# Moving the z and dt projections ahead of a group loop, and rows through DRAM, in an eight-core encoder step

## The chip, the cores and the metric

The kernel runs on all 8 cores of one Trainium2 chip. The time is the device time of the slowest core in microseconds (us). The cores exchange nothing: seven of them take 74 tokens each of the prompt of 512, the eighth takes the 32 tokens of the sample, and each carries as many tokens before its own as the recurrence and the attention window need. Every core reads all weights, in float32.

## What is computed

One layer of a hybrid encoder, for two request groups (D = 1024):

```python
mod = silu(c) @ w_ada + b_ada                  # shift1, scale1, gate1, shift2, scale2, gate2
hn = rmsnorm(x, norm_mix_pre) * (1 + sc1) + sh1
z, xbc, dt, q, k, v, gates = split(hn @ w_in)  # 2048, 4096, 32, 1024, 256, 256, 2048 columns
xbc = silu(conv4(xbc)); dt = softplus(dt + bias)
y_ssm = ssd_scan(xs * dt, dt * A, Bm, Cm, h0) + xs * d       # 8 groups of 4 heads
y_ssm = grouped_rmsnorm(y_ssm * silu(z)) * ssm_norm
y_att = window_attention(rope(q), rope(k), v, sinks)
merged = sigmoid(g_ssm) * (y_ssm @ w_ssm_out) + sigmoid(g_att) * (y_att @ w_att_out)
x = x + gate1 * rmsnorm(merged @ w_out, norm_mix_post)
hn = rmsnorm(x, norm_ffn_pre) * (1 + sc2) + sh2
g, u = split(hn @ w_ffn_in); g = conv3(g)
x = x + gate2 * rmsnorm((silu(g) * u) @ w_ffn_out, norm_ffn_post)
```

Within a chunk the scan weighs each pair of tokens s <= t with exp of the sum of `dt * A` over the tokens after s up to t: the decay sums.

## The kernel before, in words

The program is written by hand for the five engines, each with its own list of instructions, tied by semaphores; nothing reorders them. A window of 576 columns (`COLS`) of x is held transposed in `x_win`; the last 128 tokens (`own`, of which 96 are used) are those whose outputs count.

**Weights** come as one stream (`STREAM`) of pieces of [128, 2048] (1024 KB; some are shorter) over SyncE's queue into a ring of 8 slots (`raw_w`), later 12 (`raw_more`). `load_piece` requests a piece when the one that used the slot before has been read. Kinds: `ada` (modulation), `w` (keys/values, then x, B and C of the scan), `o` (all that is projected for the own tokens only).

**Own tokens** are projected by `deep_unit` and `pair_unit`: stationary tiles of 32 tokens, four abreast in the columns of the array, so that one piece is 12 matmuls; the results stand in three PSUM banks, and a fourth chunk of them in 32-partition quarters of the same banks.

**Window tokens** are projected by `weights_by_tokens` and `tokens_by_weights`: the weight is split into a high part (`split_hi`, ScalarE) and a rest (`split_lo`, VectorE), and three matmuls at the fast float32r rate make one product. Three split buffers (`SPLITS`) go round.

**Stages.** The head: four modulation blocks (`ada_piece`), the norm of x, query and C columns (`QC_O`, 8 units), dt (24 matmuls, L1292), keys and values (4 splits, 96 matmuls, L375 to L377). Then the loop over 8 groups: three projections X0, X1, B of 24 matmuls each (L386 to L388); between them the turning, the decay sums, the state and the scores of the group before (G = g - 1); then the transpose of C (L1433), two modulation pieces (L422), and z of the group: 8 matmuls against [128, 256] on the whole array (L1445), in two halves, with `outputs` and `turn_probs` of group G between them and `values` behind. The attention pair of group G goes scores, maxima (VectorE), exponentials (ScalarE), inverse sums (VectorE), probabilities (ScalarE, L698), `turn_probs` (L1404), copy (L703), `values` (L1413). The tail: branch gates, `w_att_out`, `w_ssm_out`, `w_out`, norm, the channel mixer, all by own tokens. Between the `w_ssm_out` units the modulation rows are spread over the partitions by 8 matmuls (`spread`, L1490) and copied (`rows`, L797).

A projection of the loop goes into one of three banks by its number (`bank`, `start_proj`); ScalarE empties them in order (`take`, `take_conv`).

## Time and profile before

| | us |
|---|---|
| runs shown, median (lowest to highest) | 559.27 (558.56 to 559.97) |
| profiled execution, its own time | 539.54 |
| its span, slowest core (all cores 534.9 to 537.7) | 537.7 |
| busy: TensorE / weight loads / VectorE / ScalarE / GpSimd | 484.3 / 302.1 / 260.9 / 198.1 / 33.5 |
| chain that ended last: TensorE / DMA / VectorE / ScalarE | 82% / 11% / 3% / 2% |
| moved: 124.59 MB, mean | 232 GB/s |

The page names engines PE (TensorE), PEld (its weight loads), DVE (VectorE), ACT (ScalarE), POOL (GpSimd) and SP (SyncE, which only issues transfers). A float32 matmul stands as two records. Busy shares are averages over stages with different limits, so each stage is read by itself. Times in a timeline count from the start of the span. In rows of a timeline the brackets say how long the engine stood idle before the row, and what ended that. "PEclk" is the granted TensorE clock as a share of 2.4 GHz; 0.5 is the lower level of 1.2 GHz.

### The profile page before, as it was taken

Reading aid. Unit: us, or ns where it says so; the run is one execution under the profiler, and the core shown is the slowest. Engines: PE = TensorE matmul, PEld = TensorE weight load, DVE = VectorE, ACT = ScalarE, POOL = GpSimd, SP = SyncE. Lnnn points to the kernel's source line nnn. Section 1 sums busy time; section 2 is a strip of 40 time slices with the busy share of each in tenths; the row PEclk is TensorE's granted clock in tenths of the full one; section 3 lists DMA queues with packets and bytes.
Section 4 is the critical chain, followed back from the end, with each engine's and each line's share of the span. In section 5 each row is a group of like instructions: output and inputs, shape, how many; then the busy total and the mean of one; then the engine's idle time right before and its main releaser. Section 6 shows DMA issues by size and latency. Waiting matters only on the chain.

```text
span 537.7 us, 9416 instructions; the slowest of 8 cores (534.9 to 537.7 us)
## 1 busy us (share of the span) xinstructions
PE 484.3 (90%) x3908; PEld 302.1 (56%) x3908; DVE 260.9 (49%) x541; ACT 198.1 (37%) x436; POOL 33.5 (6%) x46
## 2 busy tenths in 40 slices
PE   2267799599999999999999999999998879999993
PEld 0102257487878787878878787544544533334562
DVE  0367252647776766777776766533102120444423
ACT  1407052355463636445463634224022220223221
POOL 1000200201111110201111110100000000000000
PEclk9978999699999999999999999999998989999998
DMA  8999999516555381908365463999999959999900
GB/s 234 342 333 312 334 316 319 188 53 202 170 177 196 114 258 50 304 20 274 99 200 172 154 179 100 321 333 343 341 343 331 325 191 298 319 308 341 340 9 26
DMA packets 23330, 124.59 MB, mean 232 GB/s; under 512 B 3916, under 2 KB 7116, under 8 KB 10232
## 3 DMA queue, kind: packets, MB, share of 16 engines
q1 hardware_dynamic: 20960, 122.47, 69.8%
q10 hardware_dynamic: 2328, 1.52, 1.1%
q8 instruction: 31, 0.51, 0.4%
q14 instruction: 11, 0.09, 0.1%
HBM read 122.27 MB, written 1.71 MB: 231 GB/s over the span
## 4 chain that ended last, share of the span: by engine, by line
PE 82%; DMA 11%; DVE 3%; ACT 2%; SPq 1%; issue 1%; DVEq 0%; ACTq 0%
PE psum L397 29%; PE psum L386 9%; PE psum L388 8%; PE psum L387 8%; DMA raw_w<-in_ada 5%; DMA raw_w<-in_o 5%; PE psum L1445 5%; PE psum L422 3%; PE psum L1377 3%; PE psum L1359 2%; PE psum L1490 1%; PE psum L1386 1%; PE psum L1396 1%; PE psum L1566 1%; PE psum L1292 1%; PE psum L377 1%
## 5 line engine op out<-in xcount | busy, mean ns | idle before, releaser
L386 PE MATMUL psum<-hp_hi,w_hi 128*128 128x512 f32 x192 | 77.7, 405 | 7.0 <-ACT unseen_r L642 7.0
L388 PE MATMUL psum<-hp_hi,w_lo 128*128 128x512 f32 x192 | 75.9, 395 | 0.0
L387 PE MATMUL psum<-hp_lo,w_hi 128*128 128x512 f32 x192 | 75.9, 395 | 0.0
L990 DVE SCALAR_TENSOR_TENSOR cv<-raw_c,cpar,cv 128x512 f32<-128x512 f32 x72 | 60.4, 839 | 2.5
L422 PE MATMUL psum<-raw_w,c_pad 128*32 128x512 f32 x192 | 29.7, 699 | 24.5 <-DMA raw_w<-in_ada 24.5
L386 PEld LDWEIGHTS psum<-hp_hi,w_hi 128*128 128x128 f32 x192 | 36.7, 191 | 14.6 <-issue 7.1
L388 PEld LDWEIGHTS psum<-hp_hi,w_lo 128*128 128x128 f32 x192 | 36.7, 191 | 8.0
L387 PEld LDWEIGHTS psum<-hp_lo,w_hi 128*128 128x128 f32 x192 | 36.8, 192 | 7.0
L397 PE MATMUL psum<-raw_w,hn 128*32 128x512 f32 (+1 forms) x384 | 39.8, 567 | 0.0
L357 DVE TENSOR_TENSOR w_lo<-raw_w,w_hi 128x1024 fp32r<-128x1024 f32 x28 | 34.5, 1240 | 5.9 <-ACT w_hi L349 5.6
L349 ACT ACTIVATE w_hi<-raw_w 128x1024 fp32r<-128x1024 f32 x28 | 28.5, 1049 | 20.3 <-DMA raw_w<-in_w 17.3
L1445 PE MATMUL psum<-raw_w,own 128*128 128x256 f32 x128 | 30.9, 386 | 0.0
L676 ACT ACTIVATE th<-cv 128x512 f32<-128x512 f32 x24 | 15.2, 634 | 42.5 <-DVE cv L990 42.5
L422 PEld LDWEIGHTS psum<-raw_w,c_pad 128*32 128x32 f32 x192 | 5.1, 117 | 41.5 <-DMA raw_w<-in_ada 26.2
L1445 PEld LDWEIGHTS psum<-raw_w,own 128*128 128x128 f32 x128 | 23.1, 190 | 9.2 <-ACT cv L666 6.7
L397 PE MATMUL psum<-raw_w,x_win 128*32 128x512 f32 x192 | 22.9, 628 | 5.0 <-DMA raw_w<-in_o 2.9
L397 PEld LDWEIGHTS psum<-raw_w,hn 128*32 128x32 f32 x384 | 12.1, 110 | 24.6 <-issue 24.5
L1015 DVE TENSOR_TENSOR x_w<-psum,w_end 128x512 f32<-128x512 f32 x16 | 10.3, 686 | 31.8 <-PE psum L1369 31.8
L565 ACT ACTIVATE raw_c<-psum 128x512 f32<-128x512 f32 x24 | 14.4, 600 | 27.5 <-PE psum L388 27.5
L547 POOL TENSOR_TENSOR mod<-mod,part 128x512 f32<-128x512 f32 x8 | 13.2, 1646 | 146.9 <-ACT part L565 146.9
L681 ACT ACTIVATE b_tok<-psum 128x512 f32<-128x512 f32 x8 | 4.8, 600 | 38.8 <-PE psum L1369 38.8
L666 ACT ACTIVATE cv<-psum,cpar 128x512 f32<-128x512 f32 x24 | 19.0, 790 | 0.0
(264 smaller groups left out, 754.5 us busy)
## 6 DMA issues: line engine op xcount, KB each, us to landing
raw_w<-in_o SPq DMA_DIRECT2D x51, 1024.0 KB, 15.4
raw_w<-in_ada SPq DMA_DIRECT2D x23, 1024.0 KB, 8.5
raw_more<-in_o SPq DMA_DIRECT2D x16, 1024.0 KB, 14.2
raw_w<-in_w SPq DMA_DIRECT2D x10, 1024.0 KB, 5.0
raw_w<-in_w SPq DMA_DIRECT2D x8, 512.0 KB, 6.6
raw_more<-in_o SPq DMA_DIRECT2D x4, 768.0 KB, 10.4
raw_w<-in_o SPq DMA_DIRECT2D x4, 768.0 KB, 8.4
x_win<-in_x SPq DMA_DIRECT2D x2, 1152.0 KB, 15.8
```

The lines of the kernel that those rows point to most:

```text
L349: act.activation(w_hi[s % SPLITS][:], raw, ACT.Copy).then_inc(w_hi_done, 1)
L357: dve.tensor_tensor(w_lo[s % SPLITS][:], raw, w_hi[s % SPLITS][:].bitcast(F32), ALU.subtract).then_inc(w_lo_done, 1)
L386: pe.matmul(bank(p), wh, hp_hi[:, k, 0:WIN], start=k == 0, stop=False)
L387: pe.matmul(bank(p), wh, hp_lo[:, k, 0:WIN], start=False, stop=False)
L388: mm = pe.matmul(bank(p), wl, hp_hi[:, k, 0:WIN], start=False, stop=k == KB - 1)
L397: mm = pe.matmul(psum[OQ * q:OQ * (q + 1), banks[r], 0:width], x[:, k, OQ * rows_of:OQ * (rows_of + 1)], raw[:, at + width * chunk:at + wi ...
L422: mm = pe.matmul(out[32 * q:32 * q + 32, :], c_pad[:, 4 * u + q, 31 - j:63 - j], raw_of(("ada", m))[:, ADA_W * q:ADA_W * (q + 1)], start=f ...
L666: act.activation(out[:, 0:length], bank(p)[:, end - length:end], ACT.Identity, bias=cpar[:, t, TAPS:TAPS + 1], scale=cpar[:, t, TAPS - 1:T ...
L676: act.activation(th[n % 2][:, 0:length], out[:, 0:length], ACT.Tanh).then_inc(conv_tanh, 1)
L990: ins = dve.scalar_tensor_tensor(out=out[:, 0:length], in0=raw[:, a + k:a + k + length], scalar=cpar[:, t, k:k + 1], in1=out[:, 0:length], ...
L1377: mm = pe.matmul(psum[:, 3, a:a + GC], b_tok[:, P * n:P * (n + 1)], x_w[:, n, :], start=n in (0, TT - 1), stop=n >= TT - 2)
L1445: mm = pe.matmul(bank(p + 5)[:, 0:GC], own[:, k, :], raw_of(("o", Z_O + g))[:, GC * k:GC * (k + 1)], start=k == 0, stop=k == KB - 1)
```

## The change

- z is no longer projected in the loop but ahead of it, for the own tokens, by 8 `deep_unit`s behind query and C; its copies and the product with its sigmoid go into `y` right there (`take_z`, `gate_z`), and the scan's output is multiplied into it later.
- dt is projected by 8 plain float32 matmuls four abreast; the copy is summed over the four quarters while it is turned, by `fold`.
- The key/value projection comes behind z and uses other banks.
- The decay sums are made by two matmuls with one strict mask (`gt_r`) in place of five; the pairs s > t are masked in a small product (`cb`).
- In the loop the outputs and turned probabilities of G stand between the two modulation pieces.
- The modulation rows are folded by one matmul, written to a DRAM scratch and read back into all partitions by one DMA on SyncE's queue.
- x is requested behind the first modulation piece; the ten small constants go by SyncE's queue behind the query pieces.
- ScalarE loads the square root's table ahead of the squares.

```diff
-GATE_O = Z_O + GROUPS
+GATE_O = Z_O + KB
...
-STREAM = [("ada", n) for n in range(2 * FIRST)] + [("o", QC_O + n) for n in range(KB)] + [("w", n) for n in range(G_W)]
+STREAM = [("ada", n) for n in range(2 * FIRST)] + [("o", QC_O + n) for n in range(2 * KB)] + [("w", n) for n in range(G_W)]
 for _g in range(GROUPS):
     STREAM += [("w", G_W + 2 * _g + n) for n in range(2)] + [("ada", 2 * (FIRST + _g) + n) for n in range(2)]
-    STREAM += [("o", Z_O + _g)]
 STREAM += [("o", n) for n in range(GATE_O, O_UNITS)]
...
-                for m in range(2):
-                    load_piece(sp, m)
+                load_piece(sp, 0)
                 for n in range(2):
                     sp.dma_start(x_win[:, 4 * n:4 * n + 4], i["x"][:, 4 * n:4 * n + 4]).then_inc(in_x[n], 16)
-                for m in range(2, PLACE["w", G_W] + RAW):
+                for m in range(1, 2 * FIRST):
                     load_piece(sp, m)
-                    if m == 2 * FIRST - 1:
-                        sp.dma_start(col_mask[:], i["col_mask"]).then_inc(in_mask, 16)
-                    if m == 2 * FIRST:
-                        sp.dma_start(wdt_raw, i["w_dt"]).then_inc(in_wdt, 16)
+                sp.dma_start(col_mask[:], i["col_mask"]).then_inc(in_mask, 16)
+                sp.dma_start(wdt[:], i["w_dt"]).then_inc(in_wdt, 16)
+                for m in range(2 * FIRST, 2 * FIRST + RAW):
+                    load_piece(sp, m)
+                for name in smalls:
+                    sp.dma_start(smalls[name][:], i[name]).then_inc(in_const, 16)
+                for m in range(2 * FIRST + RAW, PLACE["w", G_W] + RAW):
+                    load_piece(sp, m)
                 nxt = PLACE["w", G_W] + RAW
                 for g in range(GROUPS):
...
+                while nxt < PLACE["o", SSM_O + 4] + SLOTS:
+                    load_piece(sp, nxt)
+                    nxt += 1
+                sp.wait_ge(rows_set, 1)
+                sp.dma_start(scratch, mod_rows[FIRST:BLOCKS]).then_inc(rows_kept, 16)
+                sp.wait_ge(rows_kept, 16)
+                spread = scratch.rearrange("j n -> (j n)").unsqueeze(0).to_broadcast((P, 4 * D))
+                sp.dma_start(rows[:].rearrange("p r n -> p (r n)"), spread).then_inc(in_rows, 16)
                 while nxt < len(STREAM):
...
-                act.wait_ge(in_wdt, 16)
-                act.activation(wdt_hi[:], wdt_raw, ACT.Copy).then_inc(wdt_hi_done, 1)
                 for s in range(SPLITS):
                     split_hi(act, s)
                 act.wait_ge(in_const, 16 * CONSTS)
                 act.activation(ident_r[:], ident[:], ACT.Copy)
-                act.activation(later_r[:], mask_gt[:, Q0:], ACT.Copy, scale=-1e30)
-                act.activation(ones_r[:], ones[:], ACT.Copy)
-                act.activation(neg_r[:], mask_le[:], ACT.Copy, scale=-1.0)
+                act.activation(gt_r[:], mask_gt[:], ACT.Copy)
                 act.activation(a_exp[:], heads[:, 1, :], ACT.Exp).then_inc(a_ready, 1)
-                act.wait_ge(own_used, KB)
+                act.wait_ge(dt_done, 1)
...
+                act.activation(dt_rows, psum[:, 4, :], ACT.Copy).then_inc(dt_read, 1)
+                for bank_, dst, rest in ((5, q_sb[:, 0:512], 0), (7, c_tok[:, 0:512], 2)):
+                    act.activation(dst, psum[:, bank_, :], ACT.Copy).then_inc(qc_act, 1)
+                    act.activation(c_tok[OQ * (rest + 1):OQ * (rest + 2), 512:], psum[0:OQ, bank_, :], ACT.Copy).then_inc(qc_act, 1)
...
-                act.wait_ge(dt_done, 1)
-                act.activation(dt_rows, psum[0:HEADS, 4, :], ACT.Copy).then_inc(dt_read, 1)
-                split_hi(act, G_S)
-                for n in range(KT):
-                    take(KV_P + n, w_used, KV_S + 4, k_sb[:, n, :]).then_inc(proj_free, 1)
...
                 act.wait_ge(in_early, 16 * 2)
                 act.activation(unseen_r[:], key_mask, ACT.Copy).then_inc(masks_ready, 1)
+                def take_z(c):
+                    if c == 2:
+                        act.wait_ge(z_ready, 1)
+                    act.activation(th[c % 2][:], psum[:, LO_BANKS[c], :], ACT.Tanh, scale=0.5)
+                    r = slice(OQ * (c + 1), OQ * (c + 2))
+                    act.activation(z_rest_th[r, :], psum[0:OQ, LO_BANKS[c], :], ACT.Tanh, scale=0.5)
+                    act.activation(y[r, 1536:], psum[0:OQ, LO_BANKS[c], :], ACT.Copy).then_inc(z_read, 1)
+                act.wait_ge(own_used, 2 * KB)
+                take_z(0)
+                split_hi(act, SPLITS)
+                take_z(1)
+                take_z(2)
+                split_hi(act, G_S)
+                split_hi(act, G_S + 1)
+                act.wait_ge(w_used, KV_S + 4)
+                for n in range(KT):
+                    act.activation(k_sb[:, n, :], psum[:, HI_BANKS[n], :], ACT.Copy).then_inc(kv_read, 1)
+                split_hi(act, G_S + 2)
                 act.wait_ge(halved, 2)
...
-                    take(p + 5, own_used, Z_O + g + 1, z_s[g % 2][:], GC, ACT.Tanh, 0.5)
-                    if g >= 1:
-                        act.wait_ge(z_gated, g)
-                    act.activation(z_c[:], bank(p + 5)[:, 0:GC], ACT.Copy).then_inc(proj_free, 1)
...
+                act.activation(rs[:, GROUPS + 3:GROUPS + 4], eps_c[:], ACT.Sqrt)
                 squares(FIN_O, HI_BANKS, GROUPS, o_squared, o_moved)
                 root(o_summed, GROUPS, GROUPS, o_root)
...
+                def gate_z(c):
+                    dve.wait_ge(z_read, c + 1)
+                    dve.scalar_tensor_tensor(out=y[:, 512 * c:512 * c + 512], in0=th[c % 2][:], scalar=1.0,
+                                             in1=psum[:, LO_BANKS[c], :], op0=ALU.add, op1=ALU.mult).then_inc(z_ready, 1)
...
+                    dve.tensor_tensor(cb[:], psum[:, 7, 0:QT], mask_le[:, Q0:], ALU.mult).then_inc(cb_ready, 1)
+                    dve.wait_ge(cb_ready, G + 1)
                     dve.wait_ge(dec_exp, G + 1)
-                    dve.tensor_tensor(dec[:, :, Q0:], dec[:, :, Q0:], repeat_mid(psum[:, 7, 0:QT], HPG), ALU.mult).then_inc(dec_ready, 1)
+                    dve.tensor_tensor(dec[:, :, Q0:], dec[:, :, Q0:], repeat_mid(cb[:], HPG), ALU.mult).then_inc(dec_ready, 1)
...
+                dve.wait_ge(in_norm, 16)
+                dve.wait_ge(row_done, 1)
+                dve.scalar_tensor_tensor(out=mod_rows[:], in0=psum[0:HEADS, 6, :], scalar=fold[0:HEADS, HEADS:], in1=norm_rows[:],
+                                         op0=ALU.add, op1=ALU.mult).then_inc(rows_set, 1)
...
-                pe.wait_ge(wdt_lo_done, 1)
+                pe.wait_ge(in_wdt, 16)
                 for k in range(KB):
-                    pe.wait_ge(h_lo, k + 1)
-                    for n, (wp, hp) in enumerate(((wdt_hi, hp_hi), (wdt_hi, hp_lo), (wdt_lo, hp_hi))):
-                        mm = pe.matmul(psum[0:HEADS, 4, :], wp[:, k, :], hp[:, k, 0:WIN], start=k == 0 and n == 0,
-                                       stop=k == KB - 1 and n == 2)
+                    q = k % 4
+                    mm = pe.matmul(psum[HEADS * q:HEADS * (q + 1), 4, :], wdt[:, k, :], x_win[:, k, 0:WIN], start=k < 4, stop=k >= 4)
                 mm.then_inc(dt_done, 1)
+                pe.wait_ge(own_kept, 1)
+                for k in range(KB):
+                    deep_unit(pe, Z_O + k, own_rows, k, 512, LO_BANKS, KB)
+                    if k == 2:
+                        pe.wait_ge(dt_read, 1)
+                        for n in range(TT):
+                            mm = pe.matmul(psum[:, 3, HEADS * n:HEADS * (n + 1)], dt_rows[:, P * n:P * (n + 1)], fold[:, 0:HEADS],
+                                           start=True, stop=True)
+                        mm.then_inc(dt_turned, 1)
+                pe.wait_ge(qc_act, 4)
+                pe.wait_ge(qc_dve, 2)
...
-                pe.wait_ge(dt_read, 1)
-                for n in range(TT):
-                    mm = pe.transpose(psum[:, 3, HEADS * n:HEADS * (n + 1)], dt_rows[:, P * n:P * (n + 1)], ident[0:HEADS, 0:HEADS])
-                mm.then_inc(dt_turned, 1)
                 pe.wait_ge(halved, 2)
                 pe.wait_ge(const_set, 7)
-                pe.wait_ge(halved, 2)
-                pe.wait_ge(masks_ready, 1)
...
-                    hs = slice(HPG * G, HPG * (G + 1))
-                    pe.matmul(sums, ones_r[:], m_hi[:], start=True, stop=False)
-                    pe.matmul(sums, ones_r[:], m_lo[:], start=False, stop=False)
-                    pe.matmul(sums, neg_r[:], bcast(da_hi[:, hs], QT), start=False, stop=False)
-                    pe.matmul(sums, neg_r[:], bcast(da_lo[:, hs], QT), start=False, stop=False)
-                    pe.matmul(sums, ident_r[:], repeat_mid(later_r[:], HPG), start=False, stop=True)
+                    pe.matmul(sums, gt_r[:], m_hi[:], start=True, stop=False)
+                    pe.matmul(sums, gt_r[:], m_lo[:], start=False, stop=True)
...
+                pe.wait_ge(z_ready, OWN_G)
                 for g in range(GROUPS):
                     G, p, s = g - 1, G_P + PER_GROUP * g, G_S + 3 * g
                     weights_by_tokens(pe, p, s)
...
                     start_proj(pe, p + 3)
                     pe.transpose(bank(p + 3)[:, 0:P], c_tok[:, P * g:P * (g + 1)], ident[:]).then_inc(c_turned, 1)
                     start_proj(pe, p + 4)
-                    for u in range(2):
-                        ada_piece(pe, 2 * (FIRST + g) + u, bank(p + 4), u == 0, u == 1)
-                    start_proj(pe, p + 5)
-                    wait_piece(pe, ("o", Z_O + g))
-                    if g == 0:
-                        pe.wait_ge(own_kept, 1)
-                    for k in range(KB):
-                        if k == KB // 2 and G >= 0:
-                            outputs(G)
-                            turn_probs(G)
-                        mm = pe.matmul(bank(p + 5)[:, 0:GC], own[:, k, :], raw_of(("o", Z_O + g))[:, GC * k:GC * (k + 1)],
-                                       start=k == 0, stop=k == KB - 1)
-                    mm.then_inc(own_used, 1)
+                    ada_piece(pe, 2 * (FIRST + g), bank(p + 4), True, False)
+                    if G >= 0:
+                        outputs(G)
+                        turn_probs(G)
+                    ada_piece(pe, 2 * (FIRST + g) + 1, bank(p + 4), False, True)
...
-                def spread(first, n):
-                    for j in range(first, first + n):
-                        if j >= 3:
-                            pe.wait_ge(row_ready, j - 2)
-                        pick = fold[:, FIRST + j:FIRST + j + 1].to_broadcast((P, P))
-                        pe.matmul(psum[:, ROW_BANKS[j], :], pick, mod[:], start=True, stop=True).then_inc(row_done, 1)
+                def fold_rows():
+                    pe.wait_ge(mod_added, GROUPS)
+                    pe.matmul(psum[0:HEADS, 6, :], fold[:, 0:HEADS], mod[:], start=True, stop=True).then_inc(row_done, 1)
...
-                    if u == 2:
-                        pe.wait_ge(mod_normed, 1)
+                    if u == 1:
                         pe.wait_ge(att_mixed, 2)
-                        spread(0, 3)
-                    if u == 4:
-                        spread(3, 3)
-                    if u == 6:
-                        spread(6, 2)
...
+                pe.wait_ge(in_rows, 16)
```

Three places show how the order moves. First the head. ScalarE, after: `dec` is the copy of dt (`dt_read`), `w_hi` the splits of the key/value weights, whose pieces are `landed0` and `landed1`.

```order
L349 ACTIVATE w_hi<-raw_w 128x1024 [waits landed0] x2
L349 ACTIVATE w_hi<-raw_w 128x1024 [waits landed1]
L621 ACTIVATE ident_r<-ident 128x128 [waits in_const]
L622 ACTIVATE gt_r<-mask_gt 128x128
L623 ACT_TABLE_LOAD
L623 ACTIVATE a_exp<-heads 128x32
L628 ACTIVATE dec<-psum 128x512 [waits h_lo,own_kept,dt_done]
L630 ACTIVATE q_sb<-psum 128x512
```

TensorE at the same place, after: dt, the first three z units, the turning of dt, the fourth.

```order
L1307 MATMUL psum<-x_win,wdt 32x512 [waits in_wdt]
L1307 MATMUL psum<-x_win,wdt 32x512 x7
L397 MATMUL psum<-raw_w,own 32x512 [waits landed0,own_kept]
...
L397 MATMUL psum<-raw_w,own 32x512 [waits landed1]
...
L397 MATMUL psum<-raw_w,own 32x512 [waits landed2]
...
L1315 MATMUL psum<-fold,dec 128x32 [waits dt_read]
L1315 MATMUL psum<-fold,dec 128x32 x3
L397 MATMUL psum<-raw_w,own 32x512 [waits landed3]
```

Before, no z stood here, and the turning of dt came behind the whole key/value projection. The slot names repeat: z uses `landed0` to `landed7`, and the key/value pieces come into slots 0 and 1 after it.

Second the round of a group, on TensorE, from the transpose of C to the values; before:

```order
L1433 MATMUL psum<-ident,c_tok 128x128 [waits proj_free]
L422 MATMUL psum<-raw_w,c_pad 32x512 [waits landed6,proj_free]
...
L422 MATMUL psum<-raw_w,c_pad 32x512 [waits landed7]
...
L1445 MATMUL psum<-raw_w,own 128x256 [waits landed0,proj_free]
...
L1393 MATMUL psum<-s,cv_c 128x256 [waits s0_ready]
L1396 MATMUL psum<-x_dt,dec 128x64 [waits dec_ready]
...
L1404 MATMUL psum<-ident,pr 128x128 [waits probs_ready]
...
L1445 MATMUL psum<-raw_w,own 128x256 x4
L1413 MATMUL psum<-p_t,k_sb 64x80 [waits dec_ready,p_t_read]
```

and after:

```order
L1448 MATMUL psum<-ident,c_tok 128x128 [waits proj_free]
L422 MATMUL psum<-raw_w,c_pad 32x512 [waits landed4,proj_free]
...
L1407 MATMUL psum<-s,cv_c 128x256 [waits s0_ready]
L1410 MATMUL psum<-x_dt,dec 128x64 [waits dec_ready]
...
L1418 MATMUL psum<-ident,pr 128x128 [waits probs_ready]
...
L422 MATMUL psum<-raw_w,c_pad 32x512 [waits landed5]
...
L1427 MATMUL psum<-p_t,k_sb 64x80 [waits dec_ready,p_t_read]
```

Both halves of z are gone, and one modulation piece went behind the turned probabilities. ScalarE's order in the round is as it was, without the two z copies: B's projection, exponentials, probabilities, C, the modulation piece's copy, the copy of the turned probabilities.

Third, SyncE in the tail, after: the two transfers of the rows stand in line with the weight pieces.

```order
L323 DMA raw_w<-in_o 128x2048 [waits own_used] x7
L508 DMA scratch_rows<-mod_rows 8x512 [waits rows_set]
L511 DMA rows<-scratch_rows 128x4096 [waits rows_kept]
L323 DMA raw_w<-in_o 128x2048 [waits own_used]
L323 DMA raw_more<-in_o 128x2048 [waits own_used] x4
```

Before, nothing stood between the pieces here.

## Rows read from the trace of the kernel before

**Rows 1.** Windows of the head and the loop: us, busy by engine, PEclk, DMA share, GB/s.

```profile
0.00:100.24 100.24, 62.89 (x369) 26.62 (x369) 43.02 (x78) 35.59 (x54) 6.15 (x15) 0.93 0.93 305
100.24:339.64 239.40, 238.99 (x1300) 187.76 (x1300) 164.42 (x316) 114.68 (x268) 26.38 (x28) 0.99 0.52 164
```

**Rows 2.** Timeline of TensorE in the head: start, us, instruction, count, idle before.

```profile
70.78 0.42 PE L1292 MATMUL psum<-hp_hi,wdt_hi 128*32 128x512 f32 x1
...
92.80 0.43 PE L1307 MATMUL psum<-ident,dec 32*128 32x32 f32 x4
100.24 0.77 PE L386 MATMUL psum<-hp_hi,w_hi 128*128 128x512 f32 x1 [7.00 <-ACT unseen_r L642]
```

**Rows 3.** Timeline of ScalarE in the head.

```profile
71.27 2.01 ACT L349 ACTIVATE w_hi<-raw_w 128x1024 fp32r<-128x1024 f32 x2 [16.03 <-DMA raw_w<-in_w]
74.60 1.06 ACT L349 ACTIVATE w_hi<-raw_w 128x1024 fp32r<-128x1024 f32 x1 [1.31 <-DMA raw_w<-in_w]
...
77.86 0.58 ACT L626 ACTIVATE q_sb<-psum 128x512 f32<-128x512 f32 x1
```

**Rows 4.** Windows of the head: late query pieces, key/value projection, first 6 us of the loop.

```profile
54.00:74.60 20.60, 17.74 (x145) 5.75 (x138) 5.08 (x9) 3.01 (x4) 3.93 (x4) 1.00 0.99 331
...
76.30:92.80 16.50, 16.50 (x73) 13.36 (x73) 6.26 (x12) 6.49 (x10) 0.00 (x0) 1.00 0.99 327
...
100.20:106.30 6.10, 6.06 (x15) 4.80 (x16) 3.19 (x5) 0.00 (x0) 3.32 (x5) 0.51 0.52 181
```

**Rows 5.** Timeline of SyncE: issue of the key/value pieces and the two behind them.

```profile
49.41 8.05 SPq L323 DMA_DIRECT2D raw_w<-in_w  x4
```

**Rows 6.** Instructions of L1433: duration min/median/max in ns, first and last start.

```profile
L1433 PE MATMUL psum<-ident,c_tok x8: 270/270/270, 123.0 to 331.0; 128*128 128x128 f32 x8
```

**Rows 7.** Timeline of TensorE in one round of the loop.

```profile
210.61 0.27 PE L1433 MATMUL psum<-ident,c_tok 128*128 128x128 f32 x1
210.81 1.92 PE L422 MATMUL psum<-raw_w,c_pad 128*32 128x512 f32 x16
...
214.50 0.59 PE L1393 MATMUL psum<-s,cv_c 128*128 128x256 f32 x2
...
215.77 0.82 PE L1404 MATMUL psum<-ident,pr 128*128 128x128 f32 x6
216.43 1.89 PE L1445 MATMUL psum<-raw_w,own 128*128 128x256 f32 x8
218.25 0.64 PE L1413 MATMUL psum<-p_t,k_sb 128*64 128x80 f32 x12
...
226.01 0.30 PE L1365 MATMUL psum<-da_hi,neg_r 128*128 128x320 f32 x1
...
226.43 0.34 PE L1369 MATMUL psum<-cv_c,cv 128*128 128x80 f32 x2
```

**Rows 8.** Timelines of ScalarE and VectorE in the same round.

```profile
213.85 1.12 ACT L698 ACTIVATE pr<-pr,stat 128x384 f32<-128x384 f32 x2 [0.43 <-DVE stat L1056]
...
216.63 0.57 ACT L703 ACTIVATE p_t<-psum 128x480 f32<-128x480 f32 x1 [0.68 <-PE psum L1404]
...
226.81 1.29 DVE L1015 TENSOR_TENSOR x_w<-psum,w_end 128x512 f32<-128x512 f32 x2 [3.51 <-PE psum L1369]
```

**Rows 9.** Timeline of TensorE in the tail: first two gate units, end of the output projection.

```profile
339.64 5.36 PE L397 MATMUL psum<-raw_w,own 128*32 128x512 f32 x48 [0.41 <-ACT z_c L760]
...
426.47 2.05 PE L1542 MATMUL psum<-own_mask,rows 128*128 128x128 f32 x16
```

**Rows 10.** Groups of TensorE by line from 389 to 411 us: busy, mean ns, idle.

```profile
L1490 PE MATMUL psum<-mod,fold 128*128 128x512 f32 x16 | 7.7, 612 | 0.0
```

**Rows 11.** Timeline of ScalarE behind the output projection.

```profile
428.57 1.28 ACT L818 ACT_TABLE_LOAD   x1
```

**Rows 12.** DMA issues of two windows: engine, count, KB, us to landing.

```profile
raw_w<-in_o SPq DMA_DIRECT2D x1, 1024.0 KB, 16.9
...
out_ffn<-g_last SPq DMA_DIRECT2D x1, 22.0 KB, 1.7
```

197 lines of the change are left out of this document (91 added, 106 removed).

## The prediction, made before the change was run

> **What bounds the kernel now.** I read the page first (busy shares, then the chain that ended last, 82% TensorE), then the windows of its three stretches, then TensorE's timeline and, at each place that the change touches, the timelines of the engines that release it. In the head, up to 100.24 us, transfers set the pace: TensorE is busy 62.89 of 100.24 us at a DMA share of 0.93 and 305 GB/s. In the group loop TensorE is busy 238.99 of 239.40 us with a DMA share of 0.52 [rows 1]. So bytes are dear in the head and TensorE time is dear in the loop; this change moves 8 MB of z weights (8 pieces of 1024 KB) from the second into the first. What the reader is to see is the price at each end.
>
> **The head.** TensorE starts dt at 70.78, right behind the query/C projection, ends the key/value projection at 92.8, and after 7.00 us of waiting for `unseen_r` starts the loop at 100.24 [rows 2]. ScalarE waits 16.03 us for the first key/value weights (71.27) and then 1.31 us for the second (74.60) [rows 3]: both landed just then, in a stretch of DMA share 0.99 and 331 GB/s [rows 4]. Their issues stand in the queue from 49.41 on [rows 5], and they land in the order of issue.
>
> In the new order these two pieces are issued behind the eight z pieces. 8 x 1.049 MB at 331 GB/s are 25.3 us, so the second is there at 74.6 + 25.3 = 99.9. ScalarE's program still has the three splits of these weights, then `ident_r`, `gt_r` and `a_exp`, **ahead** of the copy of dt (`dt_read`), and TensorE has a wait for `dt_read` behind the third of the eight z units. From the split at 74.60 to the first copy behind these conversions (77.86) it took 3.26 us [rows 3]; two small conversions fewer make it 2.9, the copy itself is 0.6: `dt_read` at 103.4. The first three z units have landed by about 78, and with 1.8 for dt and 2.68 per unit (two units took 5.36 [rows 9]) they are done near 81. So TensorE stands some 22 us with z3 to z7 already in their buffers or landing. Queued behind it: five z units, the key/value projection, the loop; VectorE and SyncE wait with it (the next slots come free by z units).
>
> From 103.4: turning dt 0.5, five units 13.4, key/value 16.5 [rows 4]. After a wait of 7.00 us the granted clock was 0.51 (the 1.2 GHz level) for 6.1 us [rows 2, 4]; I add the 3.0 that this cost, between 0 and 6. The loop starts at 103.4 + 0.5 + 13.4 + 3.0 + 16.5 = 136.8: **+36.6**. The 7.00 us wait is gone with this, since masks, dt and the queries are done during the wait and the key rotation is covered by the first two projections; the slow start of the loop goes too: -3.0.
>
> The Trainium skill (DMA: Bandwidth & Descriptors, Specifications) gives 358 GB/s as what HBM grants one core; by that figure, an estimate, the eight pieces would take 23.4 us and the head would end 1.9 us earlier. The 331 GB/s of the same stretch decides.
>
> The other edits of the head: dt as 8 plain matmuls four abreast for 24 (from 70.78 to the 76.3 of [rows 4], 5.5 us) saves under 4 us that now lie in front of a z piece still on its way: 0. x requested one piece earlier: all bytes up to the last modulation piece stay the same, and that piece starts the chain: 0. The ten small constants go from ScalarE's queue to SyncE's, behind the query weights: the same bytes before the key/value pieces, 0 (bounds -1 and +1). The z copies (three per bank, 0.6 each like the copy at 77.86) and gatings stand beside the key/value projection: 5.4 us of ScalarE beside 16.5 of TensorE, with one weight split between them that TensorE needs only 12 us after z: 0. The Trainium skill (TensorEngine Tiling (Array Packing), Performance Considerations) speaks against the packing here: it speeds TensorE but not the emptying of PSUM, which may become the bottleneck. By that rule 5.4 us more would be paid; these rows give the copies a cover three times as long.
>
> **The loop.** A group is a round from one `c_tok` transpose to the next: 8 of them, from 123.0 to 331.0, 29.7 us each [rows 6]. z costs two halves of 1.82 (216.43 to 218.25), 3.65; the three matmuls of the decay sums that go took 226.01 to 226.43, 0.42 [rows 7]. That is 4.1 per group, 32 in all, if nothing else is late. But z was also the cover of two waits, and the rows show how thin it is. In the round of 210.61 the probabilities are written from 213.85 to 214.97, 4.36 after its start, and TensorE asks for them at 215.77, after the transpose, two modulation pieces, half of z and the outputs (1.27) [rows 7, 8]. In the new order only one modulation piece (two took 1.92, so 0.96) stands there: TensorE asks at 0.20 + 0.96 + 1.27 = 2.4 and gets them at 3.9 and 4.4. Their time hangs on ScalarE, which first takes B's projection (ready only at the round's start), then does exponentials, a VectorE reciprocal and the scaling: nothing of it moves. Wait: 1.6. Then the second modulation piece follows the turned probabilities, and ScalarE's copy of it (0.60) stands **ahead** of the copy of those probabilities (0.57 [rows 8]), for which the values wait: 1.2 more. So the round gets from start to values' end in 7.5 us, where it took 8.3 (218.25 + 0.64 - 210.61), and with the 0.42 it falls by 1.2 and not by 4.1. VectorE has 3.51 us of idle time before its next `x_w` [rows 8]; it loses the gating and gains a small multiply (`cb`): 0 either way.
>
> The first round has no probabilities: -4.1. Six rounds at -1.2: -7.2. From the last transpose to the gates: -1.2. Bounds: all waits hidden, -4.1 in each, 20 less; each wait twice as long, 8 more.
>
> **The tail.** Sixteen records of the row spread go, 7.7 us, and one matmul of that kind (two records, 0.96) comes [rows 10]: -6.7. The last decay sum -0.4. The table load of 1.28 at 428.57, in the chain between the squares and the root [rows 11], is made beforehand: -1.3. In exchange the rows travel: SyncE writes them to DRAM behind the pieces then queued (16.9 from issue to landing at this place), waits, and only then requests 2 MB for 128 partitions, which VectorE needs when the output projection ends (426.47 [rows 9]). The write is requested when the fourth w_ssm_out unit is used, near 53 us after the first gate unit; with a queue of 15 to 17, 2 for the way (1.7 for a store on an empty queue [rows 12]) and 6.3 for 2.1 MB at 331 GB/s the rows are there 78 to 81 after it; the output projection ends at 86.8 (426.47 - 339.64) - 7.1 = 79.7. I take +1.0 (0 to 8, if the same 16 KB is read slower 128 times). SyncE issues no piece meanwhile: about 10 us of transfers are lost, but 12 buffers stand ahead of TensorE: 0.
>
> **Sum:** 36.6 - 3.0 - 4.1 - 7.2 - 1.2 - 6.7 - 0.4 - 1.3 + 1.0 = +13.7. The profiled execution took 539.54 (span 537.7), so 553.2, or x1.0253. The runs shown have a median of 559.27, 3.7% above the profiled one; the ratio carries over: 559.27 x 1.0253 = **573.4**.
>
> **Rivals.**
> 1. *The pause behind the third z unit doesn't come*: `dt_read` would have to be released before the key/value weights land. Then key/value starts when its own weights are split (71.27 + 25.3 + 2.4 = 99.0), the loop at 115.5, 21.3 us earlier: 531.9, or 551.3 in the runs. Against it: the order on ScalarE. With rival 2 also true, 511.6, or 530: faster.
> 2. *The two waits in the round stay hidden*, and the loop keeps its 4.1 per group: 553.2 - 20.3 = 532.9, or 552.4, not slower than before. It is the value of one round that decides: from 1.6 instead of 1.2 on, seven times, the result falls under +2%, from 3.2 on under no change. For it: VectorE and ScalarE have idle time. Against it: ScalarE's order, in which B's projection comes first.
> 3. *A cost comes on top*: the rows' way through DRAM 8 instead of 1, or the waits of the rounds half as long again (8 more), or z's nine copies of 0.6 bare in front of key/value (5.4): 558.6 to 561.2, or 579 to 582. For it: each is one wait in series with TensorE. Against it: the covers counted above.
> 4. *The change doesn't fill what it is laid into*: TensorE idles 37 us of the head, and z's 21 us would fit there if bytes didn't set its pace. That is rival 1 at its best; the DMA share of 0.99 [rows 4] speaks against it.
>
> **Numbers.** Forecast (566 to 580): 0.60. Rival 1 alone 0.09, rival 2 alone or in large part 0.15, both 0.05; rival 3 0.11. Rival 4 has no share of its own. A measurement of this kernel tells about 2% from no change, 548 to 570.5. Slower: rival 3 and the forecast, less the fifth of its case that lies below 570.5: 0.59. Within 2%: that fifth, rival 1 alone and most of rival 2: 0.34. Faster: 0.07, both rivals and the end of rival 2. Range 555 to 583: it leaves out the case with both savings and the far end of rival 3.
>
> **What would show it.** TensorE idle 20 to 24 us near 81 to 104 with ScalarE's `dec` copy as the releaser; loop start near 137; rounds of 28.9, with waits of 1.6 before the `pr` transposes and 1.2 before the values; no table load at the root; `mix<-rows` just behind the rows' landing. A loop start near 116 or rounds of 26 would make the prediction wrong.

## The result, and where the time went

| | before | changed |
|---|---|---|
| runs, median (lowest to highest), us | 558.91 (540.83 to 620.93), 10 runs | 578.9 (561.7 to 581.34), 11 runs |
| ratio, 95% interval | | 1.0395 (1.0336 to 1.0454) |
| profiled execution, its own time | 539.54 | 562.55 |
| its span, slowest core | 537.7 | 560.8 |

The change makes the kernel 4% slower. The medians hold executions in which some cores had long stretches of a lower granted clock; the ratio leaves them out, for both kernels, and stands on 540.83 to 543.22 before (4 runs) and 561.7 to 567.0 after (4 runs). The profiled execution took 23.0 us more; the forecast was 13.7 more. The chain of the changed kernel has less TensorE (70% for 82%) and more DMA (16% for 11%), and the rows' two transfers stand in it (section 4 of its page, shares by engine and by line):

```profile
PE 70%; DMA 16%; ACT 5%; SPq 5%; DVE 2%; issue 2%; DVEq 0%; ACTq 0%
PE psum L397 27%; PE psum L386 8%; PE psum L388 8%; PE psum L387 8%; DMA raw_w<-in_ada 6%; DMA raw_w<-in_w 4%; SPq L470 4%; DMA scratch_rows<-mod_rows 3%; PE psum L1391 2%; PE psum L422 2%; PE psum L1377 2%; DMA rows<-scratch_rows 2%; DMA raw_w<-in_o 2%; PE psum L1418 1%; ACT pr L711 1%
```

**The head.** TensorE's timeline of the changed kernel, core 5 (the slowest), from the end of the query columns on; columns are start, length, engine, line, operation, idle time before it and its releaser:

```profile
68.31 1.93 PE L1307 MATMUL psum<-x_win,wdt 128*32 128x512 f32 x16
72.53 9.63 PE L397 MATMUL psum<-raw_w,own 128*32 128x512 f32 x72 [2.29 <-DMA raw_w<-in_o]
103.98 1.91 PE L1315 MATMUL psum<-fold,dec 128*128 128x32 f32 x8 [21.82 <-ACT dec L628]
105.82 15.32 PE L397 MATMUL psum<-raw_w,own 128*32 128x512 f32 x120
```

72 records are three z units, 120 are five. Between them TensorE stood for 21.82 us, and the engine that released it was ScalarE, by `dec`, the copy of dt. The other seven cores stood for 21.88 to 23.03 us at the same place with the same releaser. ScalarE's own timeline there:

```profile
96.61 2.00 ACT L349 ACTIVATE w_hi<-raw_w 128x1024 fp32r<-128x1024 f32 x2 [41.17 <-DMA raw_w<-in_w]
100.46 1.06 ACT L349 ACTIVATE w_hi<-raw_w 128x1024 fp32r<-128x1024 f32 x1 [1.84 <-DMA raw_w<-in_w]
...
103.35 0.58 ACT L628 ACTIVATE dec<-psum 128x512 f32<-128x512 f32 x1
```

It stood 41.17 us for the first key/value weight, and the copy of dt, whose input TensorE had finished at 70.24, stood behind that in its program. Against [rows 3] both landings moved by 25.3 and 25.9 us (71.27 to 96.61, 74.60 to 100.46): the eight z pieces.

**Three stretches and one round**, by windows of the changed kernel, core 5 (columns: window, its length, busy time of PE, PEld, DVE, ACT, POOL, then granted clock, DMA share, GB/s):

```profile
104.10:121.10 17.00, 17.00 (x129) 5.64 (x129) 3.73 (x14) 5.77 (x9) 1.76 (x5) 0.82 0.66 200
121.10:137.50 16.40, 16.40 (x76) 13.60 (x73) 6.26 (x7) 8.06 (x12) 0.00 (x0) 1.00 0.75 243
137.50:360.60 223.10, 208.68 (x1106) 158.49 (x1105) 160.13 (x319) 104.59 (x237) 19.08 (x21) 0.98 0.37 131
185.00:195.00 10.00, 8.76 (x37) 5.38 (x38) 7.23 (x16) 4.16 (x12) 1.27 (x1) 0.52 0.60 223
```

Up to the last transpose of C TensorE is now idle 14.4 of 223.1 us in the loop; before it was idle 0.4 of 239.4 [rows 1]. The last row is new: for some 10 us the granted clock was 0.52, the 1.2 GHz level, in the middle of the loop. TensorE's rows of two rounds (transposes of C, turned probabilities, values), the one with the low clock first:

```profile
181.00 0.27 PE L1448 MATMUL psum<-ident,c_tok 128*128 128x128 f32 x1
...
184.90 1.37 PE L1418 MATMUL psum<-ident,pr 128*128 128x128 f32 x6 [1.17 <-ACT pr L718]
186.20 1.94 PE L422 MATMUL psum<-raw_w,c_pad 128*32 128x512 f32 x8
189.38 1.07 PE L1427 MATMUL psum<-p_t,k_sb 128*64 128x80 f32 x12 [1.24 <-ACT p_t L723]
...
214.36 0.27 PE L1448 MATMUL psum<-ident,c_tok 128*128 128x128 f32 x1
...
218.26 1.05 PE L1418 MATMUL psum<-ident,pr 128*128 128x128 f32 x6 [1.17 <-ACT pr L718]
...
221.55 0.64 PE L1427 MATMUL psum<-p_t,k_sb 128*64 128x80 f32 x12 [1.24 <-ACT p_t L723]
```

Both forecast waits are in every round from the second on. In the first of these two the clock fell between them: the modulation piece behind the turned probabilities (186.20) already takes 1.94 us, where the same eight records take 1.07 at full clock, and the second wait only comes after it. From 181.00 to 214.36 are 33.36 us; the rounds without a low clock take 29.27. Cores 1, 3 and 5 have one such round, core 0 one of 31.76, the other four none. In the trace of the kernel before, no core has a low clock in the loop behind its first 8 us ([rows 4] has the first 6).

**The tail**, TensorE of core 5 and of core 3, where the rows' transfer is waited for, and of core 6, where it isn't:

```profile
449.69 2.02 PE L1541 MATMUL psum<-own_mask,rows 128*128 128x128 f32 x16 [1.82 <-DMA rows<-scratch_rows]
456.57 3.76 PE L1541 MATMUL psum<-own_scaled,mix 128*128 128x128 f32 x16 [4.86 <-DVE own_scaled L1224]
449.31 3.75 PE L1541 MATMUL psum<-own_mask,rows 128*128 128x128 f32 x16 [6.40 <-DMA rows<-scratch_rows]
456.19 3.75 PE L1541 MATMUL psum<-own_scaled,mix 128*128 128x128 f32 x16 [3.13 <-DVE own_scaled L1224]
442.17 2.05 PE L1541 MATMUL psum<-own_mask,rows 128*128 128x128 f32 x16
449.34 3.57 PE L1541 MATMUL psum<-own_scaled,mix 128*128 128x128 f32 x16 [5.11 <-DVE own_scaled L1224]
```

The two idle times together are 6.68, 9.53 and 5.11: the rows cost 1.6 us on core 5, 4.4 on core 3, nothing on core 6. Core 3 also ran the first 16 matmuls at half clock (3.75 for 2.05). Cores 0, 2 and 4 don't wait either, core 1 waits 0.34 and core 7 4.29. SyncE on core 5:

```profile
422.04 0.54 SPq L508 DMA_DIRECT2D scratch_rows<-mod_rows  x1
439.77 0.34 SPq L511 DMA_DIRECT2D rows<-scratch_rows  x1
```

It requested the write at 422.04 and the read at 439.77, 17.7 later, and the rows were there 9.8 us after that, at 449.6. On the eight cores the read took 7.2 to 12.0 us.

**The sum on core 5, against the forecast**, by the first and last transposes of C: 157.4 and 360.6 in a span of 560.8, before 123.0 and 331.0 [rows 6] in 537.7.

| stretch | before | forecast | measured | miss |
|---|---|---|---|---|
| start to first transpose of C | 123.0 | 156.6 | 157.4 | +0.8 |
| seven rounds | 208.0 | 196.7 | 203.2 | +6.5 |
| last transpose to the end | 206.7 | 198.1 | 200.2 | +2.1 |
| span | 537.7 | 551.4 | 560.8 | +9.4 |

On cores 2, 4 and 6, which have neither a round at half clock nor a wait for the rows, the spans are 554.0, 552.0 and 552.7.

### The profile page after: what moved, and what is told of

Its sections match the earlier page's. It is cut to its first block, busy times and chain, and to the rows that moved or that the text cites. A ratio compares the mean times of both kernels' runs of the same rounds, so it can differ in the third digit from the quotient of the medians.

```text
span 560.8 us, 9446 instructions; the slowest of 8 cores (552.0 to 560.8 us)
## 1 busy us (share of the span) xinstructions
PE 474.8 (85%) x3930; PEld 278.8 (50%) x3930; DVE 260.8 (47%) x544; ACT 192.5 (34%) x419; POOL 30.1 (5%) x48
## 4 chain that ended last, share of the span: by engine, by line
PE 70%; DMA 16%; ACT 5%; SPq 5%; DVE 2%; issue 2%; DVEq 0%; ACTq 0%
PE psum L397 27%; PE psum L386 8%; PE psum L388 8%; PE psum L387 8%; DMA raw_w<-in_ada 6%; DMA raw_w<-in_w 4%; SPq L470 4%; DMA scratch_rows<-mod_rows 3%; PE psum L1391 2%; PE psum L422 2%; PE psum L1377 2%; DMA rows<-scratch_rows 2%; DMA raw_w<-in_o 2%; PE psum L1418 1%; ACT pr L711 1%
## 5 line engine op out<-in xcount | busy, mean ns | idle before, releaser
L1009 DVE SCALAR_TENSOR_TENSOR cv<-raw_c,cpar,cv 128x512 f32<-128x512 f32 x72 | 55.1, 765 | 2.6
L422 PE MATMUL psum<-raw_w,c_pad 128*32 128x512 f32 x192 | 32.4, 731 | 25.6 <-DMA raw_w<-in_ada 25.6
L397 PE MATMUL psum<-raw_w,own 128*32 128x512 f32 x312 | 38.4, 649 | 2.3 <-DMA raw_w<-in_o 2.3
L397 PEld LDWEIGHTS psum<-raw_w,hn 128*32 128x32 f32 x384 | 11.9, 111 | 25.9 <-issue 25.9
L397 PEld LDWEIGHTS psum<-raw_w,own 128*32 128x32 f32 x312 | 10.7, 118 | 26.9 <-issue 26.4
L582 ACT ACTIVATE raw_c<-psum 128x512 f32<-128x512 f32 x24 | 14.4, 601 | 21.9 <-PE psum L388 21.9
L564 POOL TENSOR_TENSOR mod<-mod,part 128x512 f32<-128x512 f32 x8 | 10.6, 1320 | 183.6 <-ACT part L582 183.6
L1315 PE MATMUL psum<-fold,dec 128*128 128x32 f32 x8 | 1.9, 403 | 21.8 <-ACT dec L628 21.8
```

The lines of the kernel that those rows point to most:

```text
L397: mm = pe.matmul(psum[OQ * q:OQ * (q + 1), banks[r], 0:width], x[:, k, OQ * rows_of:OQ * (rows_of + 1)], raw[:, at + width * chunk:at + wi ...
L422: mm = pe.matmul(out[32 * q:32 * q + 32, :], c_pad[:, 4 * u + q, 31 - j:63 - j], raw_of(("ada", m))[:, ADA_W * q:ADA_W * (q + 1)], start=f ...
L582: return act.activation(dst, bank(p)[:, 0:width], func, scale=scale)
L1009: ins = dve.scalar_tensor_tensor(out=out[:, 0:length], in0=raw[:, a + k:a + k + length], scalar=cpar[:, t, k:k + 1], in1=out[:, 0:length], ...
```

## The experiments

The kernels were run beside the kernel before on three chips (e1 to e4, e5 to e8, e9 to e12). In their traces most of cores 0 to 5 have long stretches with a granted clock of 0.81, in the kernel before's edits (e7, e8, e11) too, and so the times of the slowest core say little: the last column has their medians, and the kernel before has 578.5, 579.3 and 578.6 beside them. A ratio exists for e5, e6 and e10 alone. So the traces are read on cores 6 and 7, whose records show no such stretch ahead of 427 us in any kernel. Where one comes later, the span is left out and the last transpose of C stands for it. The rows of "before" and "changed" are those of the two profiled executions above. Each other row is one execution too, so a difference of 1 or 2 us in a span is not a finding.

| kernel | first C transpose, cores 6 / 7 | usual round | last C transpose | span | slowest core, median |
|---|---|---|---|---|---|
| before | 121.6 / 123.9 | 30.09 | 329.5 / 331.8 | 534.9 / 537.1 | 558.9 |
| changed | 155.8 / 156.1 | 29.27 | 355.0 / 355.3 | 552.7 / 556.8 | 578.9 |
| e1 dt first | 142.5 / 145.7 | 29.27 | 341.7 / 347.5 | 538.1 / 547.2 | 581.1 |
| e2 `p_t` first | 157.9 / 157.6 | 27.96 | 350.8 / 348.9 | 552.3 / 544.0 | 585.6 |
| e3 no waits | 155.8 / 155.4 | 26.41 | 337.8 / 337.4 | 539.6 / 535.1 | 559.1 |
| e4 rows by own queue | 156.4 / 157.3 | 29.27 | 355.5 / 359.1 | 553.3 / 555.0 | 591.2 |
| e5 = e1 + e3 and more | 144.8 / 148.5 | 26.41 | 326.8 / 330.6 | 523.1 / 530.1 | 545.8 |
| e6 = e5 + e4 | 146.4 / 147.5 | 26.41 | 328.5 / 329.5 | | 556.2 |
| e7 before, two sums | 123.2 / 123.1 | 29.70 | 328.4 / 328.3 | | 576.2 |
| e8 before, x earlier | 122.2 / 122.7 | 30.09 | 330.1 / 330.7 | | 577.7 |
| e9 key/value before z | 132.4 / 135.5 | 29.27 | 331.5 / 334.6 | 527.9 / 533.7 | 576.6 |
| e10 = e9 + e3 | 132.0 / 133.6 | 26.41 | 314.0 / 315.7 | 509.4 / 515.9 | 556.2 |
| e11 before, ScalarE's order | 123.7 / 123.1 | 30.97 | 336.9 / 336.4 | | 582.5 |
| e12 no table ahead | 156.8 / 156.8 | 29.27 | 356.0 / 356.1 | 553.6 / 559.6 | 595.1 |

The theory: the 22 us pause is ScalarE's order and nothing else (A); two waits laid bare in the round eat most of what z's leaving gives, and let the clock fall (B); the rows' way is a queue's cost (C). Rivals: z's bytes cost this anyway; the loop is held by other engines; the norm hides the rows.

### e1: dt's copy ahead of the weight splits

```diff
-                for s in range(SPLITS):
-                    split_hi(act, s)
...
                 act.activation(dt_rows, psum[:, 4, :], ACT.Copy).then_inc(dt_read, 1)
...
+                for s in range(SPLITS):
+                    split_hi(act, s)
```

> The changed kernel with one block of ScalarE's program moved: the copy of dt out of PSUM (dt_read) and the four copies of queries and C stand ahead of the splits of the first three key/value weights instead of behind them. Theory A (the pause behind the third z unit is nothing but ScalarE's order): dt_read comes right behind dt's projection, near 71 us instead of 103.9; the third z unit is followed at once by the fourth; the key/value projection starts when its second weight is split, near 103, and the loop near 116 to 119 instead of 137.5. The time falls from 562.5 to 541 to 544, that is to the time of the kernel before (540 to 543). Rival (z's transfers set the pace): TensorE then waits for z pieces or for the weights all the same, the loop starts no earlier than 130 and the time falls by less than 8.

The pause is gone, but not its whole length. TensorE, core 6:

```profile
78.90 1.08 PE L1315 MATMUL psum<-fold,dec 128*128 128x32 f32 x8
79.91 5.36 PE L397 MATMUL psum<-raw_w,own 128*32 128x512 f32 x48
85.50 8.48 PE L397 MATMUL psum<-raw_w,own 128*32 128x512 f32 x72 [0.23 <-DMA raw_w<-in_o]
101.58 0.76 PE L375 MATMUL psum<-w_hi,hp_hi 128*128 128x512 f32 x1 [7.61 <-DVE c_tok L953]
```

The first transpose of C comes 13.3 us earlier on core 6 and 10.4 on core 7, where 18 to 21 were expected. Two things took the rest: a second wait of the same kind, 7.61 us for VectorE's copy of C, which in its program stands behind the same weights' splits, and a half clock behind that wait (matmuls of 0.63 instead of 0.39). The spans fall by 14.6 and 9.6 us. The slowest core's times, 561.67 to 582.37, stay above the forecast 541 to 544. A holds for the cause of the pause, not for what its removal is worth: it had covered a second wait.

### e2 and e3: the two waits of the round

e2 exchanges two copies on ScalarE; e3 also moves the softmax ahead of B's projection.

```diff
-                    take_conv(g, B_, w_used, s + 3)
                     if G >= 0:
                         exponentials(G)
                         probabilities(G)
+                    take_conv(g, B_, w_used, s + 3)
...
+                    if G >= 0:
+                        turned_probs(G)
...
                     take(p + 4, ada_used, 2 * (FIRST + g + 1), part[:]).then_inc(proj_free, 1)
-                    if G >= 0:
-                        turned_probs(G)
```

> The changed kernel with one exchange in ScalarE's loop: the copy of the turned probabilities (p_t) ahead of the copy of the modulation piece (part). Theory B: the values no longer wait 1.24 in each of seven rounds, since the turned probabilities are there 0.96 before the second modulation piece ends; rounds of 28.1 to 28.4 instead of 29.27, the time falls by 6 to 8, to 555. If the half clock in one round on some cores (a round of 33.4 instead of 29.3) stems from the two waits together, it goes too, and the slowest core gains up to 4 more. Rival (the round is held by VectorE or ScalarE, whose work doesn't change): the wait turns up at another place of the round, which stays at 29.2, and the time stays within 1.5.

> The exchange of the run before, and also the exponentials and the scaling of the probabilities ahead of B's projection on ScalarE, where it is idle for 2.2 us waiting for that projection. Theory B: the probabilities are written 1.5 us earlier and the wait of 1.17 before their transposes goes as well; rounds of 26.8 to 27.4, seven times 2.1 less: 562.5 - 15 = 547 to 549, with the half-clock round gone 543 to 547. Rival (VectorE is the bound behind it: B's convolution starts 1.5 later): the wait moves to the next turned group, rounds stay over 28, and the time doesn't fall below 554.

Rounds of 27.96 and then 26.41: the waits are worth 1.31 and 1.55 us a round, 20 in seven rounds, somewhat more than forecast. The last transpose of C comes 17.2 and 17.9 us earlier in e3 on cores 6 and 7. The spans don't follow in step, since the rows are then waited for: 7.03 us on core 6 of e2, whose span is that of the changed kernel, and 8.73 and 4.32 on cores 6 and 7 of e3. One round in e3, TensorE, core 6, without any idle time from the transpose of C to the values:

```profile
205.75 0.27 PE L1448 MATMUL psum<-ident,c_tok 128*128 128x128 f32 x1
205.95 1.06 PE L422 MATMUL psum<-raw_w,c_pad 128*32 128x512 f32 x8
206.95 0.70 PE L1407 MATMUL psum<-s,cv_c 128*128 128x256 f32 x2
207.48 1.00 PE L1410 MATMUL psum<-x_dt,dec 128*128 128x64 f32 x8
208.32 0.82 PE L1418 MATMUL psum<-ident,pr 128*128 128x128 f32 x6
209.08 1.07 PE L422 MATMUL psum<-raw_w,c_pad 128*32 128x512 f32 x8
210.07 0.64 PE L1427 MATMUL psum<-p_t,k_sb 128*64 128x80 f32 x12
```

The half clock goes too, but not with the second wait alone: it doesn't stem from the two waits together, the case that the expectation of e2 named. Between two transposes of C, from the second round on, a round with a half clock stands on 8 of the 40 cores of the five kernels with both waits (changed, e1, e4, e9, e12), and core 2 of e4 has one behind the last transpose. In e2, which keeps the first wait, it stands on 3 of 8 cores, in four rounds. On the 32 cores of e3, e5, e6 and e10 there is none. In all 13 of these rounds the clock falls 4.5 to 4.6 us after the transpose of C, that is 0.6 to 0.7 behind the end of the first wait, and never behind the second. In e2 such a round is 1.55 us longer than the others, with both waits 2.5 or 4.1. So the wait of 1.17 for the probabilities is what these rounds have in common. Why it does this in few of the rounds and on some cores isn't settled.

### e4: the rows by ScalarE's queue

```diff
-                sp.wait_ge(rows_set, 1)
-                sp.dma_start(scratch, mod_rows[FIRST:BLOCKS]).then_inc(rows_kept, 16)
...
+                act.wait_ge(rows_set, 1)
+                act.dma_start(scratch, mod_rows[FIRST:BLOCKS]).then_inc(rows_kept, 16)
+                act.wait_ge(rows_kept, 16)
...
+                act.dma_start(rows[:].rearrange("p r n -> p (r n)"), spread).then_inc(in_rows, 16)
                 move_rest(SSM_O + INNER // P // 2, LO_BANKS, D // 4, ssm_moved)
```

> The changed kernel with the two transfers of the modulation rows requested by ScalarE's queue as soon as they are written (near 412 of the span), instead of by SyncE's queue behind eight pieces of 1 MB. Theory C (the wait for the rows and the half clock behind it are the queue's doing): the rows have landed before the output projection ends, the waits of 1.8 and 4.9 us around the turning of the rows shrink to under 1 and 3, and the stretch at half clock behind them goes on most cores; the time falls by 2 to 5. Rival (the rows' wait hides behind the norm of the output, and the low clock comes from the gap for that norm): within 1 of the changed kernel. A third possibility: 128-fold reading of the same 32 KB delays the weights behind it, and the time rises.

The issues on ScalarE's queue, core 6:

```profile
412.16 0.31 ACTq L800 DMA_DIRECT2D scratch_rows<-mod_rows  x1
417.83 0.36 ACTq L803 DMA_DIRECT2D rows<-scratch_rows  x1
```

The write needs 5.7 us (the block is 16 KB), where the changed kernel needs 17.1 on this core and 17.7 on core 5. The read then takes 17.0 us to landing beside the weights, 8.2 in the changed kernel, where nothing was queued ahead of it. The Trainium skill (DMA: Bandwidth & Descriptors, Queues, rings and completion order) says that each DMA engine goes round between the queues that have work; by that rule, the trace agrees: the write doesn't wait for the pieces on SyncE's queue, and the read shares the engines with them.

No core waits for rows any more. From the last transpose of C to the second group of 16 matmuls above (L1541, here L1538), core 6, which hadn't waited, needs 94.3 us in both kernels; core 7, which had waited 4.29, needs 92.6 instead of 98.4. Its span falls by less, 555.0 against 556.8, with a half-clock round of 2.5 in it. So the rival holds where the rows were on time, C where they weren't. The half clock behind these matmuls doesn't go: the second group still takes 3.75 on core 6, and TensorE still waits 5.12 for the norm ahead of it. The slowest core's times rise, 590.45 to 594.31 where e2 has 568.5 to 586.54; in this trace cores 0 to 5 have the clock of 0.81 from 471 to 476 us on as well. Four cores of e12, which keeps the rows on SyncE's queue, have it from 478 on, and whether the rows' way has a part in it isn't shown.

### e5 and e6: all of it together

e5 has e1's and e3's edits and moves VectorE's copies and rotation of the queries ahead of its own splits; e6 adds e4's.

```diff
-                for s in range(SPLITS):
-                    split_lo(dve, s)
...
                 dve.wait_ge(q_ready, 1)
+                for s in range(SPLITS):
+                    split_lo(dve, s)
                 dve.wait_ge(dt_turned, 1)
```

> The changed kernel with three orders rewritten: dt's copy and those of queries and C ahead of the weight splits on ScalarE, VectorE's query copies and rotation ahead of its own splits (they held the key/value projection for 7.6 us in the first experiment), and in the loop the exponentials and the scaling ahead of B's projection and p_t's copy ahead of part's. If the two costs are separate and add up: first C transpose near 138 on an undisturbed core (156 in the changed kernel), rounds of 26.4, no half-clock round, span of an undisturbed core 516 to 522 against 537 before and 552 to 554 changed; the ratio to the kernel before is 0.965 to 0.975. Rival (the head is held by the arrival of the key/value weights near 94 and 98 anyway): the first C transpose stays over 141 and the span over 523. Second rival: with the loop denser the granted clock falls elsewhere and the ratio is above 0.98.

> The kernel of the run before plus the modulation rows requested by ScalarE's queue as soon as they are written. If the rows' way matters only on cores where SyncE's queue is late, it is within 2 us of the run before, in either direction; if their wait returns once head and loop are shorter, it is 2 to 5 faster.

e5: ratio to the kernel before 0.9695 (0.963 to 0.9761), span 523.1 and 530.1. The first transpose came at 144.8, so the first rival holds for the head: TensorE waits at the first and again at the fourth key/value split, core 6:

```profile
98.80 0.49 PE L375 MATMUL psum<-w_hi,hp_hi 128*128 128x512 f32 x1 [3.51 <-DVE w_lo L357]
118.60 0.79 PE L375 MATMUL psum<-w_hi,hp_hi 128*128 128x512 f32 x1 [5.68 <-DVE w_lo L357]
```

The fourth split stands in ScalarE's program behind the first z copy and a mask that lands late:

```profile
112.70 0.52 ACT L641 ACTIVATE unseen_r<-pr 128x384 fp32r<-128x384 f32 x1 [8.55 <-DMA pr<-in_key_mask]
...
116.23 1.06 ACT L349 ACTIVATE w_hi<-raw_w 128x1024 fp32r<-128x1024 f32 x1
```

This is a third wait behind the second. With a denser loop the rows' wait is on all eight cores of e5, and in e6 on none. Core 0 of e5, then core 0 of e6:

```profile
432.66 3.64 PE L1541 MATMUL psum<-own_mask,rows 128*128 128x128 f32 x16 [8.29 <-DMA rows<-scratch_rows]
439.53 3.61 PE L1541 MATMUL psum<-own_scaled,mix 128*128 128x128 f32 x16 [3.24 <-DVE own_scaled L1224]
```

```profile
411.39 2.05 PE L1538 MATMUL psum<-own_mask,rows 128*128 128x128 f32 x16
418.56 3.36 PE L1538 MATMUL psum<-own_scaled,mix 128*128 128x128 f32 x16 [5.11 <-DVE own_scaled L1221]
```

The idle time in these rows is 6.4 us less. On cores 6 and 7, the stretch from the last transpose of C to the second group falls from 92.9 and 95.8 us to 90.0 and 90.1: that is what the traces show of C. By the times of the slowest core no gain is shown: e6 has a ratio of 0.9614 (0.9549 to 0.9678), whose interval overlaps that of e5, and it took 555.68 to 558.13 in all its executions, where e5 took 544.54 to 546.61 in five of eight. In the trace of e6 all cores have a clock of 0.81 from 428 or 440 us to the end, in that of e5 none has it behind 220; whether the rows' queue has a part in this isn't shown either.

### e9 and e10: the key/value projection ahead of z

The same pieces and products; the two key/value pieces are requested ahead of z's and projected there, into z's banks, and z into theirs, so that z's copies lie beside the loop's first projections.

```diff
-STREAM = [("ada", n) for n in range(2 * FIRST)] + [("o", QC_O + n) for n in range(2 * KB)] + [("w", n) for n in range(G_W)]
+STREAM = [("ada", n) for n in range(2 * FIRST)] + [("o", QC_O + n) for n in range(KB)]
+STREAM += [("w", n) for n in range(G_W)] + [("o", Z_O + n) for n in range(KB)]
...
-                            mm = tokens_by_weights(pe, psum[:, HI_BANKS[n], :], hp_hi[:, k, c], hp_lo[:, k, c], s, 512 * kk, 512,
+                            mm = tokens_by_weights(pe, psum[:, LO_BANKS[n], :], hp_hi[:, k, c], hp_lo[:, k, c], s, 512 * kk, 512,
...
-                pe.wait_ge(z_ready, OWN_G)
+                pe.wait_ge(kv_read, KT)
                 for g in range(GROUPS):
```

> The changed kernel with the same work and bytes in the head in another order: the two key/value weight pieces are requested ahead of the eight z pieces and the key/value projection runs ahead of z (into banks 0 to 2, z into banks 5 to 7, so that the loop need only wait for the key/value copies); dt is turned in the middle of it. The loop is the changed kernel's. If the 36.6 us of the head are an order in which TensorE waits for the last pieces with 16.5 us of work still behind them, and not the price of z's 21.4 us: key/value runs from 76 to 93 as in the kernel before, the z units follow their pieces and end near 103 (74.6 + 25.3 + 2.7), the first loop weights are split near 105.5, the first C transpose is at 125 to 129 (156 in the changed kernel), and an undisturbed core's span 523 to 528 (552 to 554 changed, 537 before). Rival (z in the head costs at least TensorE's own time for it): the first C transpose is at 140 or later.

> The run before with the loop's two exchanges on ScalarE as well (exponentials and scaling ahead of B's projection, p_t ahead of part). If both savings add up: rounds of 26.4, seven times 2.86 less than the run before, an undisturbed core's span of 503 to 508 against 537 before; ratio to the kernel before 0.93 to 0.95. Rival (the shorter head and loop run TensorE at a denser load and the granted clock falls for longer stretches): ratio 0.95 to 0.975.

e9's first transpose is at 132.4 (125 to 129 expected, 140 or later by the rival). The eight z units on core 6, and then the window from 60 us to their end:

```profile
91.60 20.81 PE L398 MATMUL psum<-raw_w,own 128*32 128x512 f32 x192
```

```profile
60.00:112.40 52.40, 50.27 (x373) 24.34 (x365) 16.02 (x42) 15.10 (x22) 3.50 (x10) 0.97 0.99 331
```

The units run without a gap from 91.60 to 112.4: I had let them end 2.7 us behind their last piece, but TensorE is busy with keys and values until 91.6, and z's own 20.8 us come on top. In this stretch TensorE is busy 50.27 of 52.40 at a DMA share of 0.99: both are full. Against the kernel before the first transpose comes 10.8 us later on core 6, less than those 20.8, since the wait of 7.00 and the slow start of the loop [rows 2, 4] are gone. The spans are 7.0 and 3.4 us under those of the kernel before; by these two cores the change is a gain with z in the head, even with both waits in the loop. In the time of the slowest core, 574.91 to 587.54 beside 577.67 to 579.75, it isn't shown.

e10: spans of 509.4 and 515.9 (503 to 508 expected), 25.5 and 21.2 under the kernel before; ratio 0.9614 (0.9579 to 0.965), in the range of the rival, which named the clock. It is the largest gain by the traces of cores 6 and 7; by the medians of the slowest core, on different chips, e5 is 10 us under it. Cores 0 to 5 have stretches at 0.81, core 4 and core 6 of e10 in the same window:

```profile
56.00:216.00 160.00, 160.00 (x869) 103.40 (x862) 79.41 (x160) 63.55 (x126) 12.92 (x19) 0.81 0.65 217
56.00:216.00 160.00, 156.91 (x970) 105.46 (x963) 97.94 (x193) 76.03 (x153) 14.47 (x21) 0.99 0.69 226
```

The rival's reason, a denser load, isn't shown by this: the kernel before's edits have stretches at 0.81 of about the same length in all (e8, core 4: 259 us; e10, core 4: 269), and the spans of cores 6 and 7, which have none, are by themselves 0.952 and 0.961 of those before.

In e10 the rows are waited for on seven of eight cores (3.1 to 8.1 us); with e4's queue it should gain a few us more, which wasn't tried.

### e7, e8, e11, e12: the small parts

e7, on the kernel before: the decay sums in place of the five (with `cb` and its multiply, as in the change).

```diff
+                    pe.matmul(sums, gt_r[:], m_hi[:], start=True, stop=False)
+                    pe.matmul(sums, gt_r[:], m_lo[:], start=False, stop=True)
```

e8, on the kernel before:

```diff
-                for m in range(2):
-                    load_piece(sp, m)
+                load_piece(sp, 0)
```

e12, on the changed kernel:

```diff
-                act.activation(rs[:, GROUPS + 3:GROUPS + 4], eps_c[:], ACT.Sqrt)
                 squares(FIN_O, HI_BANKS, GROUPS, o_squared, o_moved)
```

e11 is the edit of e3, on the kernel before.

> The kernel before with one part of the change alone: the decay sums by two matmuls with one strict mask, and the small VectorE multiply by mask_le that this needs. TensorE has 0.42 us less in each of eight groups. Prediction's price: 3.4 us less (rounds of 29.65 instead of 30.1). Rival (the sums lie beside a wait): the rounds stay at 30.1 and the time within 1.

> The kernel before with one part of the change alone: x requested behind the first modulation piece instead of the second. All bytes up to the last modulation piece are the same, and that piece starts the chain: within 1 us of the kernel before. Rival (the squares of x on ScalarE and VectorE hold the head): up to 3 us less.

> Control: the kernel before, with z still in the loop, and only the two exchanges on ScalarE in the loop. Theory B says that z's two halves covered both waits there, so there is nothing to gain: rounds stay at 30.1 and the time within 1 us. Rival (the exchanges gain by themselves, z or no z): rounds of 29 or less, and the change's loop had no hidden waits laid bare.

> The changed kernel without the small square root by which ScalarE's table is loaded ahead of the squares of the output. The load of 1.28 us returns to the chain between the squares and the root: 1.3 us more in that stretch (from the last output matmul to the next norm's transposes, 7.2 us where the rows were on time, 8.5 then), 1.3 in the time. Rival (the chain there waits for something else): no more than 0.5.

**e7**: rounds of 29.70, 0.39 less; 3.1 in eight groups, priced at 3.4. **e8**: the first transposes of C at 122.2 and 122.7 (121.6 and 123.9 before), nothing, as priced.

**e11** is a miss for both sides: rounds of 30.97, 0.9 *more*. TensorE, core 7, in front of the first half of z:

```profile
215.42 1.99 PE L1445 MATMUL psum<-raw_w,own 128*128 128x256 f32 x8 [0.81 <-ACT cv L666]
```

In the kernel before, z's bank in the loop is the one that B's projection has just filled (`p + 5` and `p + 2`, three banks), so ScalarE had to empty B first. The order that costs 2.86 a round once z has left was the better one while z was there. So this control gives B what it asked for, that nothing is gained while z's halves stand there, and the "within 1 us" doesn't hold.

**e12**: the load of 1.28 us is back in ScalarE's chain, but TensorE's wait there only grows from 5.11 to 5.55, core 6:

```profile
443.57 1.28 ACT L827 ACT_TABLE_LOAD   x1
449.06 3.75 PE L1540 MATMUL psum<-own_scaled,mix 128*128 128x128 f32 x16 [5.55 <-DVE own_scaled L1223]
```

The root in the changed kernel, ScalarE, core 6:

```profile
445.14 0.29 ACT L827 ACTIVATE rs<-ssq,eps_c 128x1 f32<-128x1 f32 x1 [0.88 <-DVE ssq L1191]
```

It has to wait 0.88 us for VectorE's sum of the squares anyway, and the load lies beside that: 0.4, the rival.

## Why the prediction was right, and where it missed

**The number.** The forecast was x1.0253, 573.4 us, in 566 to 580; measured were x1.0395 and a median of 578.9. That the median lies in 566 to 580 is in part luck: by the forecast's own way of reckoning, 559.27 x 1.0395 is 581.4. The kernel became slower, as forecast, and by the mechanism forecast; 9.4 us were missed on core 5, 0.6 to 2.6 on the three cores without a half-clock round or a wait for the rows.

**What bounds the kernel, and the head: right.** The pause was forecast at some 22 us and was 21.82, with the releaser named; `dt_read` at 103.4 (the copy stands at 103.35 for 0.58, so 103.9), the first transpose of C at 156.6 (157.4). The second key/value weight was forecast at 99.9 by 331 GB/s; its split began at 100.5. The half clock behind the pause was put at 3.0: the turning of dt and the five units took 1.91 and 15.32, 3.3 more than the 13.9 forecast for them. e1 shows the cause. The Trainium skill (DMA: Bandwidth & Descriptors, Specifications) gives 358 GB/s; by that figure the weight would have been there at 98.0, an estimate, and the trace bears out the measured rate.

**z's copies beside key/value: right.** From 121.1 to 137.5 TensorE is busy 16.40 of 16.40 us while ScalarE works 8.06. TensorE has no idle time between the five units and the loop on any core. The Trainium skill (TensorEngine Tiling (Array Packing), Performance Considerations) warns that emptying PSUM may become the bottleneck behind such packing; the 5.4 us that the prediction set beside it didn't come.

**The two waits: right in place and releaser, and mis-sized in sum.** Forecast 1.6 and 1.2, measured 1.17 and 1.24, and by e3 and e2 worth 1.55 and 1.31. The round fell by 0.82 (30.09 to 29.27), not by 1.2, which is 2.3 in six rounds; the first fell by 3.85 and not by 4.1. The mis-sized term is z's: with both waits gone (e3) the round falls by 3.68 and not by the 4.07 of z and the sums, and the sums alone give 0.39 (e7), so z gives 3.29 where its two halves were busy for 3.65. The kernel before, the first half of z in the round of [rows 7]:

```profile
212.67 1.99 PE L1445 MATMUL psum<-raw_w,own 128*128 128x256 f32 x8
```

With this row, [rows 7] and the rows of e3, the starts show where 0.33 of the 0.36 went: in the new order the two modulation pieces take 1.99 from start to start instead of 1.86, the outputs 1.37 instead of 1.27, the turned probabilities 0.76 instead of 0.66. The work that stayed became a little dearer at its new places, which a price by z's own rows leaves out.

**What failed: the term for the rounds had no clock in it.** Of the 9.4 us missed, 4.1 are one round at half clock, on core 5 as on cores 1 and 3. I had priced a fall of the clock behind the 7.00 us wait [rows 2, 4] and thus behind the 22 us one, and not behind a wait of 1.2; the loop before has no such wait, so no row of before shows what it does to the clock. By the traces of the experiments it is the first wait, 1.17 us for the probabilities, behind which the clock fell.

**The tail: 2.1 too little.** The rows' way was put at 1.0 (0 to 8) and cost 1.6 on core 5, 0 to 4.4 on others. The mechanism was right, a write requested 53 us behind the first gate unit (422.04 - 368.4 = 53.6 on core 5) and 17 us of queue (17.7). What was too small is the read: 6.3 by 331 GB/s, measured 9.8 on core 5 and 7.2 to 12.0 over the cores. The table load was put at 1.3 and is worth 0.4 (e12): I took its length for its price without looking at what it lay beside. Of the 2.1, these two terms make 1.5 (0.6 and 0.9); the rest isn't split.

**The small ones.** Decay sums 0.42 a group (0.39, e7), x earlier 0 (e8): right. dt as 8 plain matmuls and the constants on SyncE's queue were not tried by themselves.

**The rivals.** The first did not come; e1 is what it would be, and it would have given 10 to 13, not 21, since the next wait stood behind. The second did not come, and e3 is what it would be: 2.86 a round, 20 in all, as the rival had it (20.3). The third, a cost on top, is nearest in size to the profiled execution (562.55, where it said 558.6 to 561.2), but none of the three mechanisms it named came at its price: what came is the clock in a round, with part of the rows' way. What had no case: that an order of the same work exists in which the change gains (e9 by its two cores, e10 by its ratio too).

## What to carry to other kernels

When work is moved ahead of a stage, look in every engine's program for what stands *behind* an instruction that waits for the now later transfer, and when such a wait is taken away, look for the next one at once: here dt's copy (21.8 us), C's copy (7.6) and the fourth split (5.7) stood one behind the other. Work that leaves a loop takes its cover along; the order of the other engines that was right with it (e11) is wrong without it (e3), and has to be written anew. A price read from an instruction's own row is not yet its value: look at what it lies beside (the table load, 1.28 long and worth 0.4). Before a transfer-bound stage is filled with moved work, order it so that the pieces with the longest work behind them come first (e9: spans of cores 6 and 7 23 to 25 us under the changed kernel's, with the same bytes).

## What the runs showed of the hardware

- The granted clock fell to 0.5 (1.2 GHz) in single rounds whose only idle times were waits of 1.17 and 1.24 us, on some cores only; each time it fell 0.6 to 0.7 us behind the first of them. The round then took 31.8 or 33.4 us instead of 29.3, and in e2, with the first wait alone, 29.5 instead of 28.0. On the 32 cores of the kernels whose rounds have no wait it didn't fall to 0.5 in these rounds.
- On the chips of the experiments the granted clock was 0.81 over long stretches, between the two levels of 1.2 and 2.4 GHz: in e10 from 54 to 216 us on cores 4 and 5, while cores 6 and 7 of the same die stood at 0.99 (windows above). The Trainium skill (TensorE: Matmul & The Clock Gate, Seeing it yourself) names 13/16 (0.8125) as such a third state of the granted clock, and by that figure the trace agrees. It says too that the whole die is taken there; here two cores of a die were and two were not, and the measurement decides.
- One DMA that reads 16 KB of DRAM into 128 partitions (2 MB written) took 7.2 to 12.0 us on the eight cores of the changed kernel, with nothing queued ahead of it, and 14.9 to 17.0 in e4 and e6, beside weights on another queue.
